# A hybrid decoder block on eight cores: cast transfers by rows and at another place, residual loads behind the taps, first tile's squares on another engine

**Profile.** The page is one execution under the profiler, slowest core; times in us unless marked ns, Lnnn a source line. Parts: engine busy times, 40 slices in busy tenths (PEclk is TensorE's granted clock), DMA queues, the critical chain, the costliest instruction groups (busy, mean ns, idle before and its releaser), DMA issues.

```text
span 1668.6 us, 24980 instructions; the slowest of 8 cores (1657.9 to 1668.6 us)
## 1 busy us (share of the span) xinstructions
PE 1589.8 (95%) x8698; PEld 746.1 (45%) x8698; DVE 1237.4 (74%) x1775; ACT 864.3 (52%) x1651; POOL 573.1 (34%) x776
## 2 busy tenths in 40 slices
PE   2878999989999999999999999999999999999997
PEld 1434445444545454444444444444444444444443
DVE  2154686858686877687879698698697796986986
ACT  2246637273738282726628537357275374473550
POOL 1151333333333444425605315234044053241340
PEclk9989899999999999999999999999999999999999
DMA  9996746766665757968622222212222221222101
GB/s 174 158 191 167 178 126 142 153 141 148 146 163 131 175 125 171 207 207 185 215 73 72 68 89 89 61 61 82 75 76 76 89 71 56 76 89 64 64 1 63
DMA packets 123772, 196.04 MB, mean 117 GB/s; under 512 B 40112, under 2 KB 81328, under 8 KB 121776
## 3 DMA queue, kind: packets, MB, share of 16 engines
q1 hardware_dynamic: 107152, 151.71, 31.5%
q0 software_dynamic: 7792, 38.54, 14.4%
q10 hardware_dynamic: 8704, 4.20, 0.9%
HBM read 180.47 MB, written 56.14 MB: 142 GB/s over the span
## 4 chain that ended last, share of the span: by engine, by line
PE 74%; DMA 10%; DVE 8%; SPq 3%; ACT 2%; issue 1%; POOL 1%; ACTq 0%; DVEq 0%; POOLq 0%
PE ps L755 32%; PE ps L769 18%; PE ps L582 12%; PE ps L663 6%; DMA sb_taps<-glu 4%; DMA glu<-sb_glu 4%; PE ps L640 3%; SPq L327 3%; DMA sb_ada_b<-wada 2%; DMA sb_xr<-x 1%; DVE sb_xr L1049 1%; PE ps L570 1%; DVE sb_st L1024 1%; DVE sb_sc L1268 1%; DVE sb_sc L1265 1%
## 5 line engine op out<-in xcount | busy, mean ns | idle before, releaser
L755 PE MATMUL ps<-sb_hT,sb_wup 128*128 128x512 bf16 x2816 | 612.8, 380 | 2.5 <-DVE sb_xr L1059 2.5
L755 PEld LDWEIGHTS ps<-sb_hT,sb_wup 128*128 128x128 bf16 x2816 | 275.9, 98 | 337.9 <-issue 10.0
L582 PE MATMUL ps<-sb_hT,sb_win 128*128 128x512 bf16 x1792 | 403.6, 383 | 1.7 <-DVE sb_g1b L1169 0.9
L769 PE MATMUL ps<-sb_wdn,sb_gT 128*128 128x512 bf16 x1408 | 305.4, 379 | 0.7 <-DVE sb_sc L1268 0.7
L582 PEld LDWEIGHTS ps<-sb_hT,sb_win 128*128 128x128 bf16 x1792 | 175.0, 99 | 217.6 <-issue 15.0
L1460 POOL TENSOR_TENSOR sb_gT<-sb_yg,sb_sc 128x512 bf16<-128x512 f32 x176 | 224.2, 1276 | 50.1 <-ACT sb_yg L974 50.1
L769 PEld LDWEIGHTS ps<-sb_wdn,sb_gT 128*128 128x128 bf16 x1408 | 137.8, 98 | 167.1 <-DVE sb_sc L1268 1.2
L1449 POOL TENSOR_TENSOR sb_mg<-sb_sc 128x512 bf16<-128x512 f32 x64 | 105.6, 1650 | 268.5 <-DVE sb_sc L1101 268.4
L988 ACT ACTIVATE sb_yg<-ps,sb_cols 128x512 f32<-128x512 f32 x176 | 137.7, 783 | 70.5 <-PE ps L755 70.2
L988 ACT ACTIVATE sb_sc<-ps,sb_cols 128x512 f32<-128x512 f32 x176 | 136.3, 774 | 44.2 <-PE ps L755 32.4
L1265 DVE SCALAR_TENSOR_TENSOR sb_sc<-ps,sb_cols,sb_sc 128x511 f32<-128x511 f32 x176 | 130.8, 743 | 26.2 <-ACT sb_stash L991 25.2
(11 more groups left out here) (122 smaller groups left out, 1626.2 us busy)
## 6 DMA issues: line engine op xcount, KB each, us to landing
sb_xr<-x SPq DMA_DIRECT2D x64, 512.0 KB, 6.8
sb_xs<-x SPq DMA_DIRECT2D x60, 512.0 KB, 4.2
sb_taps<-glu SPq DMA_DIRECT2D x128, 134.0 KB, 6.0
x<-sb_xr SPq DMA_DIRECT2D x32, 512.0 KB, 3.8
out<-sb_xs SPq DMA_DIRECT2D x31, 512.0 KB, 2.6
wsc<-wff POOLq DMA_DIRECT2D x21, 512.0 KB, 6.8
sb_win<-win POOLq DMA_DIRECT2D x14, 512.0 KB, 34.6
sb_wup<-wsc SPq DMA_DIRECT2D x14, 512.0 KB, 10.0
```

Source lines behind the costliest of these rows:

```text
L582: mm = e.matmul(ps[:, b, :], lhsT=win[:, k, kc, :], rhs=hT[it % 2][:, kc, :], start=(kc == 0), stop=(kc == KC - 1))
L755: mm = e.matmul(ps[:, b, :], lhsT=wup[n][:, w, kc, :], rhs=hT[0][:, kc, :], start=(kc == 0), stop=(kc == KC - 1))
L769: mm = e.matmul(ps[:, b, :], lhsT=gT[:, n, s * P:(s + 1) * P], rhs=wdn[:, n, h * 512:(h + 1) * 512], start=(n == 0), stop=(n == NFF - 1))
```

**Starting point.**

- median of 3 runs: 1671.7 us (1669.1 to 1679.27)
- profiled execution: 1670.27 us
- its longest span (cores 3 and 7): 1668.6 us
- its shortest span (core 6): 1657.9 us
- TensorE busy, core 3: 1589.8 us
- VectorE, ScalarE, GpSimd busy: 1237.4, 864.3, 573.1 us

**Task.**

```
mod = silu(c) @ w_ada + b_ada;  sh1, sc1, g1, sh2, sc2, g2 = split(mod, 6)
h = layer_norm(x) * (1 + sc1) + sh1
a_val, a_gate, u_pool, gate_a, gate_b = split(h @ w_in)      # 512, 512, 512, 1024, 1024 columns
ya = causal_dwconv(a_val * sigmoid(a_gate), w_dw_a) + b_dw_a  # 31 taps, 512 channels
ya = silu(layer_norm(ya, ln_a_g, ln_a_b)) @ w_pw_a
yb = einsum(causal_multiscale_pool(u_pool), w_pool) * pool_scale   # windows 2, 4, 8, 16
mix = (sigmoid(gate_a) * ya + sigmoid(gate_b) * yb) @ w_out
x = layer_norm(ALPHA * x + g1 * mix, ln1_g, ln1_b)

h = layer_norm(x) * (1 + sc2) + sh2
v, gt = split(causal_dwconv(h @ w_up, w_dw_f) + b_dw_f)       # 3 taps, 2 x 2816 channels
x = layer_norm(ALPHA * x + g2 * ((gelu(gt) * v) @ w_down), ln2_g, ln2_b)
```

**Patch.** Four things change. ScalarE makes the four squares of tile 0, each right behind the conv output of its chunk, and GpSimd none there; a new semaphore `a_sq` tells VectorE. A cast names its rows one by one, ordered by partition, as 256 rows of 1024 elements (2048 bytes written), instead of one contiguous block. The cast at j = 7 is gone; in tiles 2 to 6 one is issued behind `load_quad` instead, and in tile 1 the two are at j = 3 and 5. And SyncE waits for the last chunk of the tile's taps (`q_tap[3]`) ahead of the first residual load.

```diff
@@ sync_program, tile loop
             if it > 0:
                 for s in range(NSUB):
+                    if s == 0:
+                        e.wait_ge(q_tap[3].sem, 64 * (it + 1))
                     load_res(it - 1, s)
@@ scalar_program, conv_out(it, c)
+            if it == 0:
+                here = yb[:, 2 * c:2 * c + 2, :].rearrange("p h b -> p (h b)")
+                if c == 0:
+                    for k in range(4):
+                        e.wait_ge(q_glu[k].sem, 16)
+                if c > 1:
+                    e.wait_ge(*v_sum.at(0, 2 * c - 3))
+                e.activation(out=squared(0, c), in_=here, func=AF.Square)._wait_ge(
+                    *a_conv.at(0, 2 * c + 1)).then_inc(a_sq.sem, 1)
@@ vector_program
+        def squares_done(it, c):
+            return a_sq.at(0, c) if it == 0 else p_sq.at(it - 1, c)
...
-                e.wait_ge(*p_sq.at(it, c))
+                e.wait_ge(*squares_done(it, c))
@@ gpsimd_program, cast_ffn
-                e.dma_start(out=wsc_d[2 * i * P:(2 * i + 2) * P, :], in_=wff_d[2 * i * P:(2 * i + 2) * P, :]).then_inc(
-                    q_cast.sem, 16)
+                rows = slice(2 * i * P, (2 * i + 2) * P)
+                e.dma_start(out=wsc_d[rows, :].rearrange("(w p) d -> p w d", p=P),
+                            in_=wff_d[rows, :].rearrange("(w p) d -> p w d", p=P)).then_inc(q_cast.sem, 16)
@@ gpsimd_program, tile loop
-                if it == 0 and g == 2:
-                    squares(0)
...
                 load_quad(it - 1)
+                if it > 1:
+                    cast_ffn(1)
...
-                if 0 < it < last and j in (1, 3, 5, 7) and (it > 1 or j > 3):
+                if 0 < it < last and j in (1, 3, 5) and (it > 1 or j > 1):
                     cast_ffn(1)
```

More of the change, by code:

```diff
@@ L221, in build_nc @@
     a_sig, a_ub, a_conv, a_ms, a_z = sig("a_sig", 4), sig("a_ub", 4), sig("a_conv", 8), sig("a_ms", 3), sig("a_z", 8)
-    a_zt = sig("a_zt", 4)
+    a_zt, a_sq = sig("a_zt", 4), sig("a_sq", 4)
     a_gate, a_xn, a_xn2 = sig("a_gate", 16), sig("a_xn", 4), sig("a_xn2", 4)
@@ L1117, in presum @@
                                 op=ALU.add).then_inc(v_sum.sem, 1)
-                e.tensor_tensor(out=nrm[2], in0=nrm[2], in1=nrm[3], op=ALU.add)._wait_ge(*p_sq.at(it, 1)).then_inc(
+                e.tensor_tensor(out=nrm[2], in0=nrm[2], in1=nrm[3], op=ALU.add)._wait_ge(*squares_done(it, 1)).then_inc(
                     v_sum.sem, 1)
@@ L1361, in squares @@
                         e.wait_ge(q_glu[k].sem, 16 * (it + 1))
-                elif c > 1 and it == 0:
-                    e.wait_ge(*v_sum.at(it, 2 * c - 3))
                 e.tensor_tensor(out=squared(it, c), in0=here, in1=here, op=ALU.mult)._wait_ge(
```

**Outcome.** Run time went down by 1.4%.

The changed kernel took 1652.9 us in the median (1650.0 to 1654.8, four runs), the kernel before 1673.5 beside it (1669.1 to 1679.3). The ratio is 0.9864, 95% interval 0.9842 to 0.9886: faster by 1.4%. The forecast was 1658 with a range of 1650 to 1667.

What follows compares the result with a forecast made beforehand. TensorE, busy 95% of the span, was taken as the bound. On core 7, 8 us from tile 0 and 6 from casts and residual rows made 14; forecast 1658 us against the median, range 1650 to 1667.

Steps and rivals of the forecast that it cites:

- tile 0: Tile 0: squares on ScalarE end TensorE's wait for the channel sums; 8 us gained.
- rival 5: Tile 0: squares make ScalarE reload function tables, tile 0 perhaps gains nothing; 1666 us, chance 0.03.
- the columns of gate 3: Tile 0, gate product 3: input projection columns land late, giving back 1.5 us on core 3.
- Rival 3: Tile 0: weights hold it, so it is worth only 3 us, the queue edits 6; 1663 us, chance 0.10.
- the pair of ones-products: Tile 0, stats: without the pause TensorE runs them at the higher clock; 1.2 us for two pairs.
- the residual wait: Tap loads: residual rows issued behind the last taps no longer delay them; 0.3 us in each of five tiles, 1.5 us.
- the place of the casts: Tiles 2 to 6: no cast ahead of the stores shortens tap waits; 5.1 us on core 7, 6.4 on core 3.
- rival 1: Tap waits go altogether, x rows also starting earlier; core 7 gains 19 us, 1653 us, chance 0.22.
- The slack of 1.3 us at the ones-products: Tiles with taps sooner: ScalarE's earlier work limits a tile's gain to about 1.3 us; 0.6 taken off.
- Rival 2: Taps: queue edits buy nothing, as x rows and x1 stores slow them; only tile 0 gains, 1664 us, chance 0.15.
- the form of the casts: Casts on GpSimd: naming rows singly instead of one block changes nothing; no gain taken.
- the length of the feed-forward part: Feed-forward part: it should keep its length; the 6.0 us wait at its entrance is untouched.

Runs made afterwards that it cites:

- e6: The changed kernel without SyncE's wait for the last taps ahead of the residual loads; ratio 0.9899 to the kernel before.
- e2: The kernel before with only the place of the casts changed (none at j = 7, one behind load_quad); ratio 0.9893 to the kernel before.
- e4: The kernel before with only SyncE's wait for the last chunk of taps added ahead of the first residual load; ratio 0.9888 to the kernel before.
- e3: The kernel before with only the form of the casts changed (rows of 2048 bytes written); ratio 1.002 to the kernel before.

**Why the prediction came out as it did.**

**Right in the mean: tile 0.** 8 us forecast; the convolution of tile 1 begins 8.0 us earlier in the mean, 7.7 counted from the end of tile 0's (7.1 on core 3, 6.1 on core 7). The reasons for the pause held: a square is 0.63 us (bound 0.84), ScalarE and VectorE are in time, and no table is loaded for it, so rival 5 is out. What I thought late next, the columns of gate 3, is late on four cores by 0.8 to 2.2 us and not on core 3. Rival 3 is out. That the pair of ones-products would get back its 0.6 us was right too. That core 3, without late columns, comes to 7.1 and not to 9.6 has another reason for 1.8 of the 2.5 us, which I had not priced: the two gate products behind the convolution ran at a lower clock than before. Windows of core 3 over them (columns as above), before and after:

```profile
81.20:88.28 7.08, 7.08 (x36) 3.05 (x32) 0.00 (x0) 2.63 (x5) 6.58 (x12) 1.00 0.92 117
```

```profile
79.20:88.09 8.89, 8.89 (x37) 3.82 (x34) 2.03 (x4) 3.26 (x6) 6.99 (x12) 0.79 1.02 175
```

The clock in this place differs from core to core in both kernels, so this is scatter and not the edit's price. That 8 fits so well is in part luck.

**Mis-sized: the residual wait.** I took 0.3 us a tile, 1.5 in all, from bounds of 0 to 0.8. It is worth 1.0 us a tile. The step that failed is the discount. The rows that I had (6.65 in tile 0 against 7.32 and 7.42) say 0.7 to 0.8, and I took 0.3 of it for no reason that a row gave. They were a fair sample: in the mean of the cores the last tap load of tile 0 takes 6.5 us in the kernel before, those of tiles 2 to 6 take 7.3, and 6.2 to 6.3 once no row is issued right behind them. So the upper bound of 0.8 was itself 0.2 too low, though single loads vary more than that (6.40 to 8.01 in one core of e6). With the discount falls the reading that rows issued later can't delay the taps. The Trainium skill says ("DMA: Bandwidth & Descriptors", section "Queues, rings and completion order") that each DMA engine consumes the descriptors of a queue in ring order, from which I had drawn that; the same page (section "Two DMAs through the same engine are not ordered") says that they only start in order and are pipelined. The second sentence is the one that bears here, in so far as the traces show that a later load can lengthen an earlier one: 7.3 us with the first row 1 us behind, 6.3 with rows 3.9 us behind, 6.2 with rows behind the landing. Why the first microseconds count and the later ones don't, no run here shows.

**Mis-sized: the place of the casts.** I forecast that 1.0 us of wait stays in each tile, read from tile 7 as the tile without a cast, and 5.1 to 6.4 us gained. The edit alone brings 2.8 us. The step that failed is not the stretch, which fell by the 0.7 us that tile 7 had shown (22.0 to 21.3 forecast, 22.2 to 21.5 measured), but what I made of it: 0.7 in each of five tiles is 3.5 us, while I subtracted 1.0 a tile from all the waits of the trace, 10.1 or 11.4 us, which credits the edit with 1.0 to 1.3 a tile. Besides, tile 7 has residual rows behind its taps too, and its stretch fell from 20.9 to 20.0 with the residual wait. So most of the 1.0 us that I left standing in each tile was what the residual rows cost (the waits are 1.1 a tile in e6, 0.4 with the residual wait), which I had priced at 0.3 in the next term. The two errors nearly cancel: 2.8 and 4.7 us, 7.5 in place of 6. Waits left in tiles 2 to 6 are 1.9 us, not 5.

**Which rival it was.** The tap waits nearly went, as in rival 1, whose 1653 is the measured time. Part of that agreement is luck: counted like the profiled executions rival 1 says 1651.3, the forecast 1656.3, and 1654.2 lies between. Its reason (rows of x that start earlier) was not tested by itself and isn't needed: the two edits together account for what the waits lost. The slack of 1.3 us at the ones-products that I held against it hardly binds: over the whole span TensorE waits there 0.9 us on core 3, 0.4 on core 6 and, at most, 2.8 on core 0, where I had taken off 0.6. Rival 2 is out, since e2 and e4 each gain.

**Right: the form of the casts, nothing.** e3 says so.

**Nearly right: the length of the feed-forward part.** From its first product to the end a core takes 942.4 us in the mean, against 940.4 in e3: 2 us are given back. They lie at the entrance. Everything arrives there 19 us earlier, but the weights, the stores of x1 and the residual rows still have to pass the same DMA engines. Windows of core 6 of the changed kernel (busy us of each engine, granted clock, DMA share, GB/s):

```profile
700.00:720.00 20.00, 19.42 (x91) 8.54 (x90) 18.13 (x23) 5.86 (x12) 7.01 (x4) 1.00 1.02 279
720.00:740.00 20.00, 17.00 (x79) 7.42 (x77) 10.51 (x20) 4.04 (x10) 3.41 (x3) 0.99 0.87 111
740.00:760.00 20.00, 15.11 (x59) 6.40 (x60) 14.99 (x22) 9.91 (x19) 3.82 (x3) 0.75 0.95 161
```

A wait of 7.9 us and a clock of 0.75 behind it. The cores that get through undisturbed, four in e3 and three here, take 90.6 us from the first up product to the first down product; the others take 98.0 to 101.6 in e3 and, but for core 3 (93.2), 102.6 to 104.1 here. In every pair of neighbours it is the one that arrives later that pays, in e3 and in the changed kernel, which is where the pairs of the table of cores come from. The later ones took 99.7 us in the mean of four in e3 and 103.0 here. Since the slowest core sets the time, this takes an estimated 3 us of the gain. Why the later one pays, and whether the neighbours hinder each other at all, no run here shows.

**The sum.** Against e3 the feed-forward part starts 7.7 us earlier with the squares, 4.9 with the place of the casts, 7.2 with the residual wait, 19.8 added up; together it is 18.6. Counted from the end of tile 0's convolution it is 7.0, 4.6 and 6.1, 17.7 added up and 17.6 together. So up to there the edits add. Over the whole span they don't quite: the mean span falls by 8.7, 5.3 and 6.4 us, 20.4 added up, and by 16.7 together, the rest being given back at the entrance. The waits removed are less than the time won (4.9 us of waits in tiles 2 to 6 and 6.1 to 7.2 us of time for the residual wait, against e3). Tile 7 gains 1.0 us more; that the rest is the clock behind the waits is argued, not shown.

**A part of before's own time was not the kernel's.** The profiled execution of before has stretches of lower granted clock with no wait ahead of them, which no later one shows. Windows of core 7, of the kernel before, then of e3:

```profile
760.00:780.00 20.00, 20.00 (x81) 8.54 (x80) 19.09 (x28) 16.27 (x33) 9.75 (x7) 0.85 0.96 181
```

```profile
760.00:780.00 20.00, 20.00 (x95) 9.09 (x93) 19.51 (x30) 18.56 (x38) 19.91 (x12) 1.00 0.91 195
```

TensorE is busy for all 20 us in both, with 81 matmuls in one and 95 in the other. I had looked at waits alone and did not see it. It struck all eight cores, and makes a comparison of two single traces too good in the mean: before against after, the mean span falls by 19.6 us, e3 against after by 16.7. The longest span is 1668.6 us in both kernels.

**What to carry to other kernels.**

A load issued on a queue right behind another one can slow it, although it was issued later. Here 3.9 us of distance, in a load of 6.3, were enough, so try to hold the less urgent one until the urgent one is half way rather than until it has landed, and find out what room it has: here it was 5 to 6 us. Before you take one tile as the model of "without X", list everything else in which it differs, take the difference that it shows as it is, and take means over cores and tiles, since a single DMA row is worth its scatter. A stage that waits for its transfers can give back some of what is won ahead of it, on the slowest core first, and reordering its loads may only move the wait from one load to the next.

**What the runs showed of the hardware that I had not expected.**

- Residual rows (512 KB each) issued from 1 us behind a tap load (134 KB) on, on one queue, lengthen it from 6.2 to 7.3 us; issued 3.9 us behind, they leave it at 6.3.
- Casting by rows of 2048 bytes in place of one block changes no transfer near it: the stretch is 22.2 us both ways, with 65% more packets on GpSimd's queue.
- Seven waits of 4.8 us cost 46 us, not 34: on the slowest core the granted clock fell from about 0.989 to 0.979 with them.
- The busy share of the DMA engines says little of what they move: between 700 and 760 us on core 6 it is 0.87 to 1.02 while the rate is 111 to 279 GB/s.
